# An encoder kernel on eight cores: seven weight tiles of the own stage in freed buffers, reordered transfers, and GpSimd's systems after VectorE's

## The edit

The five large work buffers of the wide stage (`s[0]`, `s[1]`, `y`, `sq`, `r`) become shared buffers that outlive it. Each takes one tile of the own stage when its last use in the wide stage is over, so seven tiles (these five and the two staging buffers) are loaded within the wide stage and one slot is allocated behind it. In the own stage the attention mask is loaded first, then the systems of VectorE, then the rotation tables; GpSimd's systems are loaded ahead of tile 10 and the per-layer input ahead of tile 14. VectorE solves for 6 more units after its last rotation, and for 7 units instead of 5 beside each attention tile. GpSimd waits for the end of VectorE's solve before it begins its own.

```diff
@@ -269,13 +269,13 @@
 class Stream:
 
 
-    def __init__(self, core, name, src, first, slots, ring):
-        self.core, self.name, self.ring = core, name, ring
-        self.src, self.first, self.slots, self.early = src, first, slots, ring.stages
-        self.landed, self.used, self.p_landed = core.sems(name + "_landed", slots), core.sem(name + "_used"), core.sem(name + "_p_landed")
+    def __init__(self, core, name, src, first, slots, early):
+        self.core, self.name, self.early = core, name, early
+        self.src, self.first, self.slots = src, first, slots
+        self.landed, self.used, self.p_landed, self.mask_landed = core.sems(name + "_landed", slots), core.sem(name + "_used"), core.sem(name + "_p_landed"), core.sem(name + "_mask_landed")
 
     def allocate(self, ctx):
-        self.tiles = sb(self.core.nc, ctx, self.name + "_tiles", [P, self.slots - self.early, D_MODEL])
+        self.tiles = sb(self.core.nc, ctx, self.name + "_tiles", [P, self.slots - len(self.early), D_MODEL])
 
     def load_after(self, e, J):
 
@@ -284,7 +284,7 @@
     def slot(self, J):
 
         i = J % self.slots
-        return self.ring.stage[:, (self.ring.n + i) % self.early, :] if i < self.early else self.tiles[:, i - self.early, :]
+        return self.early[i][:, 0:D_MODEL] if i < len(self.early) else self.tiles[:, i - len(self.early), :]
 
...
@@ -292,9 +292,6 @@
 
     def load(self, e, J):
 
-        if J < self.early:
-            b = self.ring.n + J - self.early
-            e.wait_ge(self.ring.split[b % 2], b // 2 + 1)
         if J >= self.slots:
             self.done(e, J - self.slots)
         e.dma_start(self.slot(J), self.src[self.first + J]).then_inc(self.landed[J % self.slots], 16)
...
@@ -448,6 +445,7 @@
 PIECES_A = wide_pieces()
 AUX_A = {piece: u for u, piece in enumerate(p for step in sorted(PIECES_A) for p in PIECES_A[step])}
 SLOTS_A = max(PIECES_A) // KT + 1
+EARLY_AT = {Q_AT - 1: (0, 1), Q_AT + 1: (2, 3), NA - 2: (4, 5), NA - 1: (6,)}
 N_TURNS = sum(piece[0] == "turn" for piece in AUX_A)
 TK = 3
...
@@ -529,9 +527,7 @@
         e.tensor_tensor(EM[:, i % 2, :], EM[:, i % 2, :], SC[:, i % 2, :], ALU.mult).then_inc(S.wd_system, 1)
 
     with ExitStack() as ctx:
-        y = sb(nc, ctx, "wd_y", [P, TOK])
-        s = [sb(nc, ctx, f"wd_s{i}", [P, SLOTS * LEN]) for i in range(2)]
-        sq, r = sb(nc, ctx, "wd_sq", [P, TOK]), sb(nc, ctx, "wd_r", [P, TOK])
+        s, (y, sq, r) = shared[0:2], shared[2:5]
         ab_T = s[1]
...
@@ -548,11 +544,27 @@
         with nc.Block() as block:
             @block.sync
             def _(e):
+                def load_early(J):
+
+                    if J < 2:
+                        t = max(t for t in convs if kind_of(t) == "v" and t % 2 == J)
+                        aux_is_full(e, AUX_A["turn", t, SLOTS - 1])
+                    elif J == 2:
+                        e.wait_ge(S.wd_activated, len(convs))
+                    elif J == 3:
+                        aux_is_full(e, AUX_A["qones", 0, 1])
+                    elif J == 4:
+                        e.wait_ge(S.wd_ready, QKH + 1)
+                    else:
+                        b = NA - ring.stages + J - 5
+                        e.wait_ge(ring.split[b % 2], b // 2 + 1)
+                    stream.load(e, J)
+
                 for t in range(SLOTS_A + 1):
                     if t + ring.stages < NA:
                         ring.load(e, t + ring.stages)
-                    elif t < NA:
-                        stream.load(e, t + ring.stages - NA)
+                    for J in EARLY_AT.get(t, ()):
+                        load_early(J)
                     for step in range(KT * t - 1, KT * t + 7):
                         for piece in PIECES_A.get(step, ()):
                             kind, n, c = piece
...
-SOLVE_EARLY, SOLVE_BESIDE = 3.0, 5.0
+SOLVE_EARLY, SOLVE_BESIDE = 3.0, 7.0
...
@@ -1000,15 +1012,16 @@
         with nc.Block() as block:
             @block.sync
             def _(e):
-                for J in range(stream.early, N_OWN + stream.slots):
-                    if J == 3:
-                        for t, name in ((cos, "c_cos"), (sin, "c_sin")):
-                            e.dma_start(t[:, :], io[name]).then_inc(S.ow_tables, 16)
-                        stored.systems(e)
-                        solver.load_wide(e, d_n)
-                    if J == 6:
-                        stored.others(e)
+                e.dma_start(mask_in[:, :], io["c_keymask"][0].partition_broadcast(MASK_ROWS)).then_inc(stream.mask_landed, 16)
+                stored.systems(e)
+                solver.load_wide(e, d_n)
+                stored.others(e)
+                for t, name in ((cos, "c_cos"), (sin, "c_sin")):
+                    e.dma_start(t[:, :], io[name]).then_inc(S.ow_tables, 16)
+                for J in range(len(stream.early), N_OWN + stream.slots):
+                    if J == 10:
                         solver.load_rest(e, d_n, io["c_unit"])
+                    if J == 14:
                         e.dma_start(p_in[:, :, :], io["p"].rearrange("k p t -> p k t")).then_inc(stream.p_landed, 16)
                     stream.load(e, J)
 
...
@@ -1102,15 +1115,16 @@
                 rotation(2)
                 solver.wide.advance(SOLVE_EARLY)
                 rotation(3)
...
+                solver.wide.advance(2 * SOLVE_EARLY)
...
@@ -1160,7 +1174,6 @@
         with nc.Block() as block:
             @block.sync
             def _(e):
-                e.dma_start(mask_in[:, :], io["c_keymask"][0].partition_broadcast(MASK_ROWS)).then_inc(S.at_mask, 16)
                 for k in range(3):
                     delta.load_keys_values(e, k)
                 delta.zero_rows(e)
...
                 e.wait_ge(S.at_zero, 1)
                 e.activation(one[:, :], ct["ones"][0:MASK_ROWS, 0:KEYS], ACT.Copy).then_inc(S.at_mask_ready, 1)
-                e.wait_ge(S.at_mask, 16)
+                e.wait_ge(stream.mask_landed, 16)
                 e.activation(mask[:, :], mask_in[:, :], ACT.Copy).then_inc(S.at_mask_ready, 1)
                 for c in range(VT):
                     take_values(c)
@@ -1324,6 +1337,7 @@
             @block.gpsimd
             def _(e):
                 e.memset(out[:, :, LEN:OWN], 0.0).then_inc(S.at_zero, 1)
+                e.wait_ge(solver.S.sv_wide_done, 1)
                 solver.start_rest(e)
...
@@ -1852,15 +1866,16 @@
         d_n, d_u = scratch("dn_systems", [SYSTEMS, CH, CH]), scratch("dn_inverses", [SYSTEMS, HALF_P, CH])
         d_aqk, d_qd = scratch("dn_aqk", [len(OWN_CHUNKS), HALF_P, VH * CH]), scratch("dn_qd", [len(OWN_CHUNKS), P, VH * CH])
         stage = sb(nc, ctx, "w_stage", [P, 2, D_MODEL])
+        shared = [sb(nc, ctx, f"w_shared{i}", [P, SLOTS * LEN if i < 2 else TOK]) for i in range(5)]
         stored = Stored(core)
         with ExitStack() as wide:
             u = [sb(nc, wide, f"u_{part}", [P, KT, WIDE], F32R) for part in ("hi", "lo")]
             ring = Ring(core, wide, "wa", io["weights"], 0, NA, stage, 2)
-            stream = Stream(core, "wb", io["weights"], NA, SLOTS_B, ring)
+            stream = Stream(core, "wb", io["weights"], NA, SLOTS_B, shared + [stage[:, (NA + i) % 2, :] for i in range(2)])
             for name in ("valid", "sel", "a_log", "dt_bias"):
                 ct[name] = sb(nc, wide, "ct_" + name, late[name])
             phase_head(core, ct, ring, u, u_own)
-            phase_wide(core, ct, ring, stream, stored, u, ak, av, dn, (d_k, d_v, d_n, d_aqk, d_qd))
+            phase_wide(core, ct, ring, stream, stored, shared, u, ak, av, dn, (d_k, d_v, d_n, d_aqk, d_qd))
         stream.allocate(ctx)
...
         with ExitStack() as early:
-            p_in = sb(nc, early, "p_in", [P, 2, OWN])
+            p_in, mask_in = sb(nc, early, "p_in", [P, 2, OWN]), sb(nc, early, "mask_in", [MASK_ROWS, TOK])
             queries = sb(nc, early, "queries", [P, AH * LEN])
             solver = Solver(core, early)
-            phase_own(core, ct, stream, stored, solver, delta, u_own, ak, queries, z, p_in, d_n)
-            phase_attention(core, ct, stream, solver, delta, u_own, ak, queries, av, att, p_in, ple, gates, d_u)
+            phase_own(core, ct, stream, stored, solver, delta, u_own, ak, queries, z, p_in, mask_in, d_n)
+            phase_attention(core, ct, stream, solver, delta, u_own, ak, queries, av, att, p_in, mask_in, ple, gates, d_u)
         phase_delta(core, ct, delta, dn, o_sum, hT, gated, (d_aqk, d_qd))
         phase_tail(core, ct, stream, att, o_sum, z, gates, ple, hT, y_out)
```

More of the change, by code:

```diff
@@ L473, in others, with phase_wide @@
         e.wait_ge(self.qd, 16 * len(OWN_CHUNKS))
-def phase_wide(core, ct, ring, stream, stored, u, ak, av, dn, dst):
+def phase_wide(core, ct, ring, stream, stored, shared, u, ak, av, dn, dst):
     nc = core.nc
@@ L981, in start_rest, with phase_own @@
```

(9 more changed lines are left out.)

## The program it belongs to

```python
def encoder_layer(h, pe, ...):
    u = rms_norm(h, norm_mix)
    proj = u @ w_in
    dn_qkv, dn_z, dn_b, dn_a, at_q, at_k, at_v, gate_dn, gate_at = split_cols(proj, IN_SPLITS)
    qkv = jax.nn.silu(centred_depthwise_conv(dn_qkv, dn_conv_w))
    ...
    o_fwd = gated_delta_chunked(dq, dk_, dv_, g[:, :, 0], beta[:, :, 0])
    o_bwd = flip(gated_delta_chunked(flip(dq), flip(dk_), flip(dv_), flip(g[:, :, 1]), flip(beta[:, :, 1])))
    o_dn = rms_norm(o_fwd + o_bwd, dn_out_norm) * silu(dn_z)
    y_dn = o_dn @ w_dn_branch
    ...
    y_at = block_attention(aq, ak, av) @ w_attn_branch
    merged = sigmoid(gate_dn) * y_dn + sigmoid(gate_at) * y_at
    h = h + merged @ w_o
    h = h + square(relu(rms_norm(h, norm_mlp) @ w_up)) @ w_down
    h = h + sigmoid(rms_norm(h, norm_ple) @ w_ple_gate) * (pe @ w_ple)

def gated_delta_chunked(q, k, v, g, beta):
    ...
    a = where(strict, einsum("bhncd,bhnsd->bhncs", kb, k) * decay, 0.0)
    sol = triangular_solve(a + eye(DN_CHUNK), rhs, lower=True, unit_diagonal=True)
    ...
    _, o = lax.scan(step, s0, xs)      # chunk after chunk
```

## Baseline

| what | value |
|---|---|
| time, median of 3 runs | 1019.79 us (1014.18 to 1031.57) |
| time of the profiled execution | 1014.05 us |
| span of its slowest core (core 5) | 1011.8 us, others from 993.7 us |
| TensorE matmul busy | 846.1 us, 84% |
| VectorE, ScalarE, GpSimd busy | 426.1, 339.7, 257.3 us |
| mean granted clock of core 5 | 0.920 of full speed |
| own stage, TensorE's first to next stage | 411.1 to 486.3 us |
| attention stage, to its last ScalarE work | 486.3 to 630.1 us |
| TensorE busy from 430 to 460 us | 13.5 of 30 us, DMA share 1.00, clock 0.68 |
| TensorE busy from 620 to 640 us | 8.2 of 20 us |

### Profiler output for the unedited kernel

One profiled execution on the slowest core, in us unless ns is written; L12 is line 12 of the kernel. 1 busy time (PEld: TensorE's weight loads), 2 busy tenths in 40 slices (PEclk: granted clock), 3 DMA queues, 4 the chain that ended last, 5 costly groups with the idle time before them and its releaser, 6 DMA issues. The chain is left out here.

```text
span 1011.8 us, 14422 instructions; the slowest of 8 cores (993.7 to 1011.8 us)
## 1 busy us (share of the span) xinstructions
PE 846.1 (84%) x5663; PEld 757.6 (75%) x5663; DVE 426.1 (42%) x815; ACT 339.7 (34%) x542; POOL 257.3 (25%) x245
## 2 busy tenths in 40 slices
PE   3089898988887999648679997478899999999998
PEld 1068897876777877548458776367688999999998
DVE  4817766444543232053099973234453321110003
ACT  3514786544444421514243443122112012110003
POOL 0520001123320343100699910246651000000000
PEclk9589999998895999878798999589999999999999
DMA  7011133233324122897722225467441676777772
GB/s 231 9 42 43 45 88 71 70 61 71 75 72 108 62 50 61 189 230 252 169 77 63 84 79 152 21 148 184 119 106 33 217 220 209 225 223 225 225 226 70
DMA packets 80893, 124.09 MB, mean 123 GB/s; under 512 B 33277, under 2 KB 53712, under 8 KB 80450
## 3 DMA queue, kind: packets, MB, share of 16 engines
q1 hardware_dynamic: 77466, 111.97, 41.8%
q10 hardware_dynamic: 3360, 11.19, 3.6%
HBM read 105.68 MB, written 15.70 MB: 120 GB/s over the span
## 5 line engine op out<-in xcount | busy, mean ns | idle before, releaser
L642 PE MATMUL psum<-u_hi,wa_hi 128*128 128x352 f32 (+2 forms) x440 | 117.6, 369 | 33.6 <-PEq L327 32.0
L642 PEld LDWEIGHTS psum<-u_hi,wa_hi 128*128 128x128 f32 (+1 forms) x440 | 77.5, 202 | 56.5 <-issue 49.2
L783 DVE SCALAR_TENSOR_TENSOR wd_y<-psum,ct_taps,wd_y 128x171 f32<-128x171 f32 x304 | 98.1, 389 | 49.4 <-ACT wd_y L662 47.7
L642 PE MATMUL psum<-u_lo,wa_hi 128*128 128x352 f32 (+2 forms) x440 | 103.5, 337 | 0.0
L642 PE MATMUL psum<-u_hi,wa_lo 128*128 128x352 f32 (+2 forms) x440 | 103.3, 336 | 0.0
L903 POOL TENSOR_TENSOR wd_system<-wd_decay,ct_strict 57x456 f32<-57x456 f32 x21 | 22.5, 1074 | 242.1 <-ACT wd_decay L703 157.3
L642 PEld LDWEIGHTS psum<-u_lo,wa_hi 128*128 128x128 f32 (+1 forms) x440 | 81.3, 201 | 1.5
L642 PEld LDWEIGHTS psum<-u_hi,wa_lo 128*128 128x128 f32 (+1 forms) x440 | 80.4, 199 | 1.5
L691 ACT ACTIVATE wd_tk<-psum 57x384 f32<-57x384 f32 x84 | 39.8, 480 | 74.9 <-PE psum L601 54.5
L1737 PE MATMUL psum<-tl_mlp_in,wb_tiles 128*128 128x172 f32 x384 | 56.8, 309 | 0.0
L1737 PE MATMUL psum<-tl_mid,wb_tiles 128*128 128x172 f32 x384 | 56.7, 309 | 0.0
(11 more groups left out here) (257 smaller groups left out, 1565.8 us busy)
## 6 DMA issues: line engine op xcount, KB each, us to landing
wb_tiles<-in_weights SPq DMA_DIRECT2D x84, 512.0 KB, 4.6
w_stage<-in_weights SPq DMA_DIRECT2D x49, 512.0 KB, 4.8
wb_tiles<-in_weights ACTq DMA_DIRECT2D x12, 512.0 KB, 4.0
dn_v<-wd_tk SPq DMA_DIRECT2D x56, 96.0 KB, 2.3
dl_k<-dn_k SPq DMA_DIRECT2D x42, 128.0 KB, 3.0
dl_v<-dn_v SPq DMA_DIRECT2D x42, 128.0 KB, 3.0
hd_x_in<-in_x SPq DMA_DIRECT2D x8, 528.0 KB, 10.1
w_stage<-in_weights ACTq DMA_DIRECT2D x6, 512.0 KB, 4.0
```

The costliest lines, as they stand in the source:

```text
L642: ins = e.matmul(acc_bank(t, b)[0:m, 0:c1], w[:, k, :], xs[:, k, b * SPAN:b * SPAN + c1], start=(k == 0 and n == 0), stop=(k == KT - 1 and ...
L783: ins = e.scalar_tensor_tensor(own, acc_slot(t, sl, o), ct["taps"][:, conv_no(t), sl, PAD + o:PAD + o + 1], own, ALU.mult, ALU.add)
```

## Timing with the edit

The changed kernel takes 1023.64 us in the median of 20 runs, the kernel before, run on the same chips, 1015.75 us in the median of 20. The change makes the kernel slower, by 6 us, and clearly so, where a gain of the same size was forecast. The profiled execution took 1023.45 us, its slowest core (core 4) 1021.7 us, the others from 1006.6 us.

What follows compares the result with a forecast made beforehand. Own stage, two solves now in turn, then scan were taken to bound the kernel: 28 us saved ahead, nearly eaten by the turn-taking, scan at 641 instead of 645.5 us; predicted 1014 us, 1001 to 1028 us 8 times in 10.

Steps and rivals of the forecast that it cites:

- its sum up to the scan: Stage begin 467, VectorE done 562, GpSimd done 631, scan begins 641 us instead of 645.5: a gain of 4.5 us.
- The attention stage begins at about 467 instead of 486 us.: Own stage: most of TensorE's 19.3 us wait for weights goes, with seven weight tiles there before the stage starts.
- The mask's wait of 8.7 us goes.: TensorE's 8.7 us wait for the attention mask goes, as the mask is loaded a stage earlier.
- 95 us from the stage's start: Attention stage: VectorE's solve takes 95 us, with no mask wait, more solved early, seven units beside each tile, no neighbour.
- 69 us: GpSimd's solve without VectorE beside it: 56 columns and 10,830 elements take 69 us, ending at 631 us.
- I take 10: From GpSimd's store to the scan's first work: 10 us instead of 16.4, behind fewer transfers; scan begins at 641 us.
- TensorE idle for some 45 us, and nothing changes behind it.: TensorE stands idle some 45 us before the scan; from the scan on, nothing changes.
- The way to the slower side: Attention tiles grow to over 11 us, VectorE ends near 575, store takes 16.4, scan begins near 660, kernel 1034 us.

## Looking back

### Why the forecast of a small gain was wrong

The forecast was 1014 us, a gain of 6 us on the 1019.79 us known then (its sum up to the scan gives 4.5); measured were 1023.64 against 1015.75 us, a ratio of 1.0059 (1.0037 to 1.0081), a loss of 6 us.

**The main cause of the loss is the wait that lets GpSimd begin only when VectorE is done.** With this wait alone taken out of the changed kernel it took 1003.76 us, a ratio of 0.985 (0.974 to 0.997) to the kernel before; with the wait alone put into the kernel before, that kernel took 1068.08 us, a ratio of 1.051 (1.041 to 1.061). From the begin of the attention stage to the scan it is 171.6 us with the wait: 90.0 for VectorE, 70.4 for GpSimd, 11.2 to store and change stages. Without it the two work beside each other, VectorE's share takes 110.0 us, GpSimd is done 5 us earlier, and the scan begins when attention itself is over, 152.1 us after the stage's begin. The neighbour costs VectorE 20 us and GpSimd 35 (70.0 to 105.0), but these are hidden under attention; the 70 us in series are not. (Means of the 8 cores.)

This cost the forecast had foreseen: it said that the solves in turn eat nearly all of the gain ahead of them. What was wrong is the size of that gain.

- *"The attention stage begins at about 467 instead of 486 us."* This is the step that failed. TensorE's whole wait for weight tiles, 19.3 us, was subtracted from the stage's begin. In the mean of the cores the stage began 5.3 us earlier (482.9 to 477.6 us), on the slowest core at 485.7 instead of 486.3 us, so 14 us of the forecast were not there. They went two ways. First, the own stage became 12.3 us shorter (72.0 to 59.7 us), not 19.3. The 19.3 us were the longest of the 8 cores, the mean was 16.5; and 4.8 us of wait were left (2.2 to 6.2 us), because the stage still loads 2.03 MB for GpSimd's solve ahead of its last six tiles. With this load moved into the next stage the own stage took 54.1 us and that wait was gone. Second, the wide stage became 7.0 us longer (410.9 to 417.9 us), some 5 to 6 us of it by the change. The early tiles stand in SyncE's program ahead of the wide stage's last stores: SyncE stopped 16.1 us for the buffer of tile 4 to be free, and the stores of finished systems behind it were issued up to 10 us late, so that GpSimd stood idle for 9.4 to 11.5 us and the query rows came later (the interval from the first to the second block grew from 11.2–13.2 to 16.1–18.2 us). With tiles 4 to 6 issued behind the stores the interval was 11.2 to 12.6 us again, but the own stage longer by the same 5 us. A wait for a transfer on one engine was taken as removable. In the own stage the transfers' own throughput stood behind it (DMA share 0.86 to 1.07 in the changed kernel's stage up to its last tiles), and in the wide stage an early load had its price in SyncE's order.
- *The mask's wait of 8.7 us goes.* It went; it is part of the next term.
- *"95 us from the stage's start" for VectorE.* 90.0 us were measured, against 129.7 before. The mechanism and the size were right: with GpSimd beside it again it was 110.0 us, so the missing neighbour makes half of the difference.
- *"69 us" for GpSimd without a neighbour.* 70.2 us on the slowest core. Right.
- *"I take 10" from GpSimd's end to the scan.* 11.2 us in the mean. Right. But the sum was set against the scan's begin on core 5 of the kernel before, 28.1 us behind VectorE's end; in the mean of the cores these were 25.0 us, so 3 us less were to be gained there.
- *TensorE idle for some 45 us, and nothing changes behind it.* The idle time was 41.4 us on the slowest core, and from the scan on the kernel took 365.1 us against 366.2.

In the mean, then: 5.3 us from an earlier stage and 39.7 us from VectorE's faster share, against 56.5 us more from VectorE's end to the scan (25.0 to 81.5); together 11.5 us later, where the forecast had 4.5 us earlier. These are two single executions; the repeated runs put the loss at 6 us.

The way to the slower side was named with VectorE's end near 575 us and the scan near 660 us, by attention tiles that grow under more solving. On the slowest core these moments came at 575.8 and 656.5 us, but not for that reason: VectorE's share took 5 us less than forecast, and the stages ahead of it ended later.

The forecast worked with the slowest core of one execution alone.

The Trainium skill, "DMA: Bandwidth & Descriptors", section "Queues, rings and completion order", says that each transfer engine takes the descriptors of a queue in ring order. By that rule two large loads issued just before a small store go ahead of it, and the trace agrees: the store of the finished system, issued 0.5 us behind tile 5, had landed 9.5 us later, after both tiles (5.8 and 6.7 us from their issue). The 9.8 us from the end of that system to the issue of its store lie ahead of this and are SyncE's stop.

### What to carry to other kernels

When two engines slow each other, add up what each order costs on the path that ends last, and not in busy time: here turn-taking saved 18 us of VectorE's and 33 us of GpSimd's busy time and put off the next stage by 19.5 us, because the overlap had been hidden under attention. Before counting an engine's wait for a transfer as gain, ask whether the transfers or their order set it; where the queues are full, moving a load only moves its cost. A load that first waits for its buffer holds up all that its engine issues behind it (here 16.1 us), so it should not stand ahead of a store that someone waits for. What is not needed in a stage (here 2.03 MB of systems used 90 us later) should not be loaded ahead of what is.

### What the runs showed of the hardware

- The price of working side by side is uneven. With two SBUF inputs on either side, VectorE's steps took 1.17 to 1.23 times as long, GpSimd's 1.7 times (662 to 1142 ns at 270 elements).
- GpSimd's solve hardly differs from core to core: from its first to its last step 69.6 to 69.8 us alone, and 99.3 to 101.0 us beside VectorE in the kernel before.
- A TensorE without work is granted the lower clock. These are stretches of the changed kernel's core 4 (busy us of PE, PEld, DVE, ACT, POOL with counts, then granted clock, share of the transfer engines, GB/s):

```profile
600.00:620.00 20.00, 14.49 (x109) 13.22 (x107) 0.00 (x0) 5.12 (x13) 17.96 (x27) 1.00 0.25 79
620.00:640.00 20.00, 0.00 (x0) 0.00 (x0) 0.00 (x0) 0.00 (x0) 17.65 (x31) 0.51 0.00 0
640.00:660.00 20.00, 2.36 (x11) 2.39 (x12) 2.48 (x3) 0.29 (x1) 7.36 (x18) 0.50 0.24 26
660.00:700.00 40.00, 32.08 (x347) 27.43 (x348) 18.45 (x34) 13.13 (x15) 23.00 (x15) 0.98 0.61 137
```

The clock falls to 0.50, the lower of its two levels, 1.2 GHz, after TensorE's last matmul of attention (it ended at 616.3 us), and is back at 0.98 in the stretch in which the scan works. The longer idle time thus cost no further clock: the scan and the tail took 365.1 us against 366.2.
